# Opening of the gate product: chunk order, and who scales the residual state

## The edit

The scaling of the 16 tiles leaves ScalarE's program and becomes a GpSimd program of its own, in an order that gives chunks 0, 1, 3, 2. All chunk work takes that order. On ScalarE and VectorE, the work of chunks 0 and 1 moves ahead of the split of the fifth gate weight half (`MLATE + 4`), that of chunk 3 behind the fifth's and around the sixth's, and that of chunk 2, the large one, behind the sixth's and around the seventh's.

```diff
-    SCALE_ORDER = [k for kk in range(HK) for k in (kk, HK + kk)]
+    SCALE_ORDER = [0, 8, 1, 9, 6, 14, 7, 15, 2, 10, 3, 11, 4, 12, 5, 13]
+    CHUNK_ORDER = (0, 1, 3, 2)
+    place = CHUNK_ORDER.index
...
-            def prescale(k):
-                act.wait_ge(hlo_done, turn_of(k) + 1)
-                if k >= 6:
-                    act.wait_ge(put[k % NSLOT], 16 * (k // NSLOT + 1))
-                s_.activation(home(k), home(k), ACT.Copy, scale=B.plenw[:, k:k + 1]).then_inc(prescaled, 1)
...
-            for k in (0, 1, 2, 3, 5, 4):
-                second_high(k)
+            second_high(0)
+            second_high(1)
+            second_high(2)
+            second_high(3)
             high(MLATE + 3)
-            for k in SCALE_ORDER[:4]:
-                prescale(k)
+            second_high(5)
             act.wait_ge(ssq_done, 1)
             for x in range(2):
                 last = s_.activation(rstd_ln[:, halves[x]], ssq[x], ACT.Ln, bias=B.eps[:, 0:1], scale=1.0 / D)
             last.then_inc(ln_done, 1)
-            for k in SCALE_ORDER[4:]:
-                prescale(k)
-                if k == 4:
-                    high(MLATE + 4)
+            second_high(4)
...
-            for c in range(4):
-                gate_high(mixed_hi[:, 0:2, g_chunks[c], :], g_raw_both(c), 4 * c + 2)
-                gate_high(mixed_hi[:, 2, g_chunks[c], :], g_raw(1, 0, c), 4 * c + 4)
-                if c == 1:
-                    high(MLATE + 5)
+            gate_highs(0)
+            gate_highs(1)
+            high(MLATE + 4)
+            high(MLATE + 5)
+            gate_highs(3)
             high(MLATE + 6)
+            gate_highs(2)
             act.wait_ge(ln_done, 1)
-            act.wait_ge(t_low, LOW + 5)
+            act.wait_ge(t_low, LOW + 7)
             s_.activation(rstd, rstd_ln, ACT.Exp, scale=-0.5).then_inc(rstd_ready, 1)
...
-                dve.wait_ge(prescaled, (2, 4, 12, 16)[c])
+                dve.wait_ge(prescaled, (2, 4, 16, 8)[c])
...
-            for k in (0, 1, 2, 3, 5, 4):
+            for k in (0, 1, 2, 3):
                 second_low(k)
+            gate_made(0)
             low(MLATE + 3)
-            gate_made(0)
+            second_low(5)
             gate_made(1)
+            second_low(4)
+            gate_low(0, 0)
+            gate_low(0, 1)
             low(MLATE + 4)
-            for c in range(2):
-                gate_low(c, 0)
-                gate_low(c, 1)
-            gate_made(2)
+            gate_low(1, 0)
+            gate_low(1, 1)
             gate_made(3)
             low(MLATE + 5)
-            for c in range(2, 4):
-                gate_low(c, 0)
-                gate_low(c, 1)
+            gate_made(2)
+            gate_low(3, 0)
+            gate_low(3, 1)
             low(MLATE + 6)
+            gate_low(2, 0)
+            gate_low(2, 1)
             scale_plain(0)
             scale_plain(1)
...
+        @block.gpsimd
+        def _(pool):
+            for k in SCALE_ORDER:
+                pool.wait_ge(hlo_done, turn_of(k) + 1)
+                pool.wait_ge(hhi_done, turn_of(k) + 1)
+                pool.wait_ge(squared, KD)
+                if k >= 6:
+                    pool.wait_ge(put[k % NSLOT], 16 * (k // NSLOT + 1))
+                nc.gpsimd.tensor_scalar(home(k), home(k), B.plenw[:, k:k + 1], None, ALU.mult).then_inc(prescaled, 1)
```

More of the change, by code:

```diff
@@ L3169, in gate_keep @@
                 if p == 0:
-                    act.wait_ge(t_low, LOW + 5)
-                    act.wait_ge(t_made, MADE + 11)
+                    act.wait_ge(t_low, LOW + 7)
+                    act.wait_ge(t_made, MADE + 15)
                 else:
@@ L3267, in gate_high, with gate_highs @@
                 s_.activation(dst, src, ACT.Copy).then_inc(t_high, 1)
-            for c in range(4):
-                gate_high(mixed_hi[:, 0:2, g_chunks[c], :], g_raw_both(c), 4 * c + 2)
-                gate_high(mixed_hi[:, 2, g_chunks[c], :], g_raw(1, 0, c), 4 * c + 4)
-                if c == 1:
-                    high(MLATE + 5)
+            def gate_highs(c):
+                gate_high(mixed_hi[:, 0:2, g_chunks[c], :], g_raw_both(c), 4 * place(c) + 2)
+                gate_high(mixed_hi[:, 2, g_chunks[c], :], g_raw(1, 0, c), 4 * place(c) + 4)
+            gate_highs(0)
[3 more added lines that the diff above has]
+            gate_highs(3)
             high(MLATE + 6)
+            gate_highs(2)
             act.wait_ge(ln_done, 1)
-            act.wait_ge(t_low, LOW + 5)
+            act.wait_ge(t_low, LOW + 7)
             s_.activation(rstd, rstd_ln, ACT.Exp, scale=-0.5).then_inc(rstd_ready, 1)
             act.wait_ge(unit_done, MLATE + 6)
-            for c in range(4):
+            for c in CHUNK_ORDER:
                 gate_high(fhi[:, g_chunks[c], HALF:T], g_raw(1, 1, c), 16)
@@ L3431, in gate_made @@
             def gate_made(c):
-                dve.wait_ge(prescaled, (2, 4, 12, 16)[c])
+                n = MADE + 4 * place(c)
+                dve.wait_ge(prescaled, (2, 4, 16, 8)[c])
                 x11, x12, x21, x22 = g_raw(0, 0, c), g_raw(0, 1, c), g_raw(1, 0, c), g_raw(1, 1, c)
@@ L3436, in gate_made @@
                 v.tensor_tensor(x12, x22, x12, ALU.subtract).then_inc(t_made, 1)
-                dve.wait_ge(t_made, MADE + 4 * c + 1)
+                dve.wait_ge(t_made, n + 1)
                 v.tensor_tensor(x22, x22, x11, ALU.subtract).then_inc(t_made, 1)
-                dve.wait_ge(t_made, MADE + 4 * c + 3)
+                dve.wait_ge(t_made, n + 3)
                 v.tensor_tensor(x21, x21, x22, ALU.subtract).then_inc(t_made, 1)
@@ L3443, in gate_low @@
                 order, dst, src, hi = (
-                    (2 * c + 1, mixed_lo[:, 0:2, g_chunks[c], :], g_raw_both(c), mixed_hi[:, 0:2, g_chunks[c], :]),
-                    (2 * c + 2, mixed_lo[:, 2, g_chunks[c], :], g_raw(1, 0, c), mixed_hi[:, 2, g_chunks[c], :]),
-                    (9 + c, flo[:, g_chunks[c], HALF:T], g_raw(1, 1, c), fhi[:, g_chunks[c], HALF:T]))[which]
+                    (2 * place(c) + 1, mixed_lo[:, 0:2, g_chunks[c], :], g_raw_both(c), mixed_hi[:, 0:2, g_chunks[c], :]),
+                    (2 * place(c) + 2, mixed_lo[:, 2, g_chunks[c], :], g_raw(1, 0, c), mixed_hi[:, 2, g_chunks[c], :]),
+                    (9 + place(c), flo[:, g_chunks[c], HALF:T], g_raw(1, 1, c), fhi[:, g_chunks[c], HALF:T]))[which]
                 dve.wait_ge(t_high, LOW + order)
@@ L3452, in scale_plain @@
                 dve.wait_ge(rstd_ready, 1)
-                dve.wait_ge(t_low, LOW + (5, 7, 7, 12)[jj])
+                dve.wait_ge(t_low, LOW + (7, 5, 5, 12)[jj])
                 dve.wait_ge(t_made, MADE + 16)
```

## What the kernel has to compute

```python
def mixer_output(x, m_out, a_out, p, w_out, ple_proj, ple_norm, ple_gate):
    h = x + jnp.concatenate([m_out, a_out.astype(x.dtype)], axis=-1) @ w_out
    gate = jax.nn.sigmoid(rms_norm(h, ple_norm) @ ple_gate)
    return h + gate * (p @ ple_proj)
```

## Where the time went without the edit

| what | value |
|---|---|
| median of 3 runs | 1944.87 us (1936.5 to 1945.85) |
| the profiled execution | 1940.34 us, span 1938.7 us |
| busy over the span: TensorE, VectorE, ScalarE, GpSimd | 1832.7, 1327.5, 995.9, 115.0 us |
| stretch 1760 to 1800 us: TensorE, VectorE, ScalarE, GpSimd busy | 33.14, 31.96, 23.95, 0.00 of 40 us |
| granted TensorE clock in that stretch | 0.91 |
| granted TensorE clock, 1800 to 1900 us | 1.00 |

### Its profile

One profiled execution on the slowest core, in us unless ns is written; L12 is line 12 of the kernel. 1 busy time (PEld: TensorE's weight loads), 2 busy tenths in 40 slices (PEclk: granted clock), 3 DMA queues, 4 the chain that ended last, 5 costly groups with the idle time before them and its releaser, 6 DMA issues. The chain is left out here.

```text
span 1938.7 us, 39005 instructions
## 1 busy us (share of the span) xinstructions
PE 1832.7 (95%) x14415; PEld 1588.2 (82%) x14415; DVE 1327.5 (68%) x2311; ACT 995.9 (51%) x1916; POOL 115.0 (6%) x250
## 2 busy tenths in 40 slices
PE   7999999999999899978999988999998999998998
PEld 7999999999999766666767665666665899998998
DVE  6977778877766455457787764555555668776886
ACT  8555555544443333336787763344433544456554
POOL 0000000000000111100000001212111000000000
PEclk9999999999999999999999998999999999999999
DMA  5345554333476525334444439889886553453653
GB/s 191 123 144 155 158 162 152 110 112 112 132 210 167 194 82 201 139 146 151 153 130 146 164 122 332 311 327 332 322 320 242 206 176 112 147 166 106 211 181 99
DMA packets 165070, 346.30 MB, mean 179 GB/s; under 512 B 36621, under 2 KB 55694, under 8 KB 162322
## 3 DMA queue, kind: packets, MB, share of 16 engines
q1 hardware_dynamic: 151768, 305.53, 47.5%
q0 software_dynamic: 11520, 37.76, 5.3%
q10 hardware_dynamic: 1594, 0.53, 0.1%
HBM read 297.85 MB, written 54.16 MB: 182 GB/s over the span
## 5 line engine op out<-in xcount | busy, mean ns | idle before, releaser
L415 PE MATMUL mm<-x_hi,w_hi 128*128 128x288 f32 x640 | 192.5, 301 | 0.0
L415 PE MATMUL mm<-x_hi,w_lo 128*128 128x288 f32 x640 | 188.4, 294 | 0.0
L415 PE MATMUL mm<-x_lo,w_hi 128*128 128x288 f32 x640 | 188.4, 294 | 0.0
L478 ACT ACTIVATE w_hi<-region 128x1024 fp32r<-128x1024 f32 x96 | 101.5, 1058 | 152.6 <-PE mm L415 97.2
L664 DVE TENSOR_TENSOR w_lo<-region,w_hi 128x1024 fp32r<-128x1024 f32 x96 | 117.1, 1220 | 74.3 <-ACT w_hi L478 73.2
L3322 DVE TENSOR_TENSOR o_w_lo<-wide,o_w_hi 128x1024 fp32r<-128x1024 f32 x98 | 119.7, 1222 | 47.0 <-ACT o_w_hi L3119 46.4
L3119 ACT ACTIVATE o_w_hi<-wide 128x1024 fp32r<-128x1024 f32 x98 | 103.3, 1055 | 76.2 <-PE o_mm L2981 58.7
L415 PE MATMUL mm<-mixed_hi,w_hi 128*128 128x288 f32 x480 | 141.7, 295 | 0.0
L415 PE MATMUL mm<-mixed_lo,w_hi 128*128 128x288 f32 x480 | 141.6, 295 | 0.0
L415 PE MATMUL mm<-mixed_hi,w_lo 128*128 128x288 f32 x480 | 141.3, 294 | 0.0
L1777 DVE TENSOR_TENSOR a_comp_lo<-wide,a_page_hi 128x512 fp32r<-128x512 f32 x144 | 92.7, 686 | 48.6 <-ACT a_page_hi L1771 48.5
(11 more groups left out here) (552 smaller groups left out, 5035.2 us busy)
## 6 DMA issues: line engine op xcount, KB each, us to landing
wide<-pages SPq DMA_DIRECT2D x256, 256.0 KB, 4.9
region<-w_in SPq DMA_DIRECT2D x76, 512.0 KB, 3.6
s_kv<-pages POOLq DMA_DIRECT2D x128, 256.0 KB, 7.8
s_kv<-pages SPq DMA_DIRECT2D x128, 256.0 KB, 7.8
wide<-w_o SPq DMA_DIRECT2D x64, 512.0 KB, 4.2
fresh<-w_in SPq DMA_DIRECT2D x20, 512.0 KB, 3.9
m_state<-state SPq DMA_DIRECT2D x4, 2056.0 KB, 11.1
s_wnd<-win_pages SPq DMA_DIRECT2D x8, 1024.0 KB, 10.6
```

The lines of the kernel that those rows point to most:

```text
L415: last = nc.tensor.matmul(dst, w[:, q % RING, kk, :], f[:, kk, :], start=kk == 0 and i == 0, stop=kk == HK - 1 and i == 2)
L478: s_.activation(whi[:, q % RING], src, ACT.Copy).then_inc(whi_done, 1)
```

## Measured

Run time stayed within half a per cent, up by 0.24%.

The changed kernel took 1947.28 us (median of 12 runs, 1944.62 to 1950.53), the kernel before 1942.8 us in as many runs beside it: a ratio of 1.0024, 95% interval 1.0014 to 1.0033. It is slower by about 4.5 us. The span of the profiled execution went from 1938.7 to 1944.4 us.

The account below looks back on a forecast made before the run. TensorE was taken as the limit, with one hole worth 8.6 us at most; once it closed, the chain to the pairs would limit, leaving about 6 us: 1944.9 - 6 = 1939 us, range 1933 to 1946.

Parts of the forecast that it names:

- the price of a GpSimd tile: Scaling state tiles on GpSimd: 0.96 us per 576 columns, so 16 tiles end near 1760, or near 1766 slowed by VectorE.
- Sharing memory access: Strongest way to a loss: GpSimd scaling beside VectorE over 2.2 us a tile, large chunk some 13 us late, 1951 us.
- The hole that was to close: TensorE's 6.56 us idle in the plain gate tiles, plus about 2 us slow clock; worth 8.6 us at most, closes.
- The chain to the pairs: Last plain gate weight's split to first pair: load, sums, another split, 8.0 us; becomes the limit, pairs about 6 us earlier.

## Review

### Why the prediction was wrong

The time foretold was 1939 us, 1933 to 1946; the measured median is 1947.28 us, slower than before where a gain of 6 us was forecast.

**The step that failed: the price of a GpSimd tile.** It was put at 0.96 us, from a GpSimd copy of 256 columns, so that 16 tiles would end near 1760, or near 1766 if VectorE slowed them. They took 2.03 us each in the mean and ended at 1775.97. The change has a multiply by a per-partition scalar (one number for each row of the tile). By itself, with VectorE idle, it took 1.72 us for 576 columns; the same tiles only copied took 0.89 us at the least and 1.09 us in the mean. The extrapolation over columns held, that from one operation to another did not. No row of the kernel before showed GpSimd doing this very operation, but one stood nearer than the copy, a GpSimd multiply of two 128x256 tiles in an earlier stage:

```profile
L1489 POOL TENSOR_TENSOR m_sgz<-m_sgz,landing 128x256 f32<-128x256 f32 x16 | 11.1, 729 | 0.5 <-DMA landing<-m_norm_w 0.5
```

Carried over columns in the same way, its 729 ns give an estimate of 1.64 us for 576 columns, close to the 1.72 us measured. It has two inputs where the change has one, so the closeness may be partly chance; but it was a multiply.

The Trainium skill, GPSIMD Engine Reference, section Engine selection, calls one-input elementwise work on GpSimd roughly line-rate. Here the copy took 0.89 us at the least, where ScalarE takes 0.68 us a tile; the multiply, at 1.72 us, is 2.5 times ScalarE's time, which does not agree, and the measurement decides.

**This is the main cause of the outcome.** VectorE waited 10.14 us for the 16th tile before it could form the large chunk, the split of the seventh weight half stood behind that chunk, and TensorE stood idle for 6.53 us. With GpSimd only copying the tiles, and the same order and waits, the wait was gone and the kernel took 1939.19 us, 0.9978 of the kernel before; with ScalarE scaling the eight tiles of the large chunk, it took 1935.67 us, 0.9974.

**Sharing memory access.** The prediction named GpSimd slowed by VectorE as the strongest way to a loss, at over 2.2 us a tile and 1951 us. The outcome came by that way's chain, but the slowing was the smaller part: 4.7 us of GpSimd's 32.2 us, less than the 6 us that the prediction allowed for it (1760 to 1766). The multiply's own price was about 12 us over the forecast (16 x 1.717 against 16 x 0.96 us). The 4.7 us are still as much as the kernel lost: by an estimate from these lengths, with no slowing the hole would shrink from 6.53 to about 1.8 us and the kernel would be about level with the one before, not 6 us faster. No run took the slowing alone away while GpSimd multiplied, so this is not shown.

**The hole that was to close.** Before, TensorE stood idle for 6.56 us until VectorE had split the sixth weight half; the prediction had that split done before TensorE asks. That held: it ended at 1765.86 us (foretold near 1763.5), and TensorE went on to it without a wait. In its place a hole came one half later; there the prediction allowed 0 to 2 us, and it was 6.53 us.

**What was not seen.** In the changed kernel the small chunks stand ahead of two splits of state tiles (5 and 4) in VectorE's program and wait for GpSimd; TensorE lost 0.57 and 1.65 us there, and its clock was at half for over 3 us behind them. But these stalls did not set the end: with those two splits put first, the stalls were gone, the hole grew from 6.53 to 10.93 us, and the kernel took 1950.88 us.

**The chain to the pairs.** From the end of the last plain gate weight's split to the first pair the prediction read 8.0 us, and said that this would move as a whole. It did: it was 8.15 us after (1793.23 to 1801.38), and 8.14 us with the large chunk on ScalarE (1778.50 to 1786.64). The pairs behind kept their pace: 143 us to the end in both kernels.

**Order and engine.** The two parts of the change pull against each other. With the new order alone and ScalarE scaling, the kernel took 1938.79 us, 0.9976 of the kernel before (0.9959 to 0.9994; 1943.59 us beside it): most of the gain of 6 us that was forecast is there, and moving all the scaling to GpSimd turned it into a loss of about 4.5 us.

### What to carry to other kernels

Price an operation on an engine by a row of that operation on that engine; where there is none, look through the whole kernel for the nearest kind. Here a GpSimd multiply of another stage would have given 1.64 us, where the copy gave 0.96 and the measurement 1.72 us. When work moves to an engine that was idle, ask what stands in order behind its last result: here one late tile held a chunk, and the chunk held a weight split that had been ready for it for about 17 us (1766.4 to 1783.1). Whether that split, placed ahead of the chunk, would have closed the hole was not tried. And work that fills the idle time of a fast engine (ScalarE, 5.44 us for eight tiles) can be better than an idle slow one.

### What the runs showed of the hardware

GpSimd and VectorE slowed each other, and single instructions show which of them paid. GpSimd's multiply took 1.72 us with VectorE idle and up to 2.88 us beside it. VectorE's 128x288 subtraction took 0.46 us with GpSimd idle, and 1.00 or 0.44 us beside it; the GpSimd tile in work during those two was not slowed (1.715 us).

TensorE's clock did not follow the length of a stall alone. In the changed kernel two stalls of 0.57 and 1.65 us were followed by a granted clock of 0.50, the lower of the two levels, 1.2 GHz. With the large chunk on ScalarE, the same two stalls (0.56 and 1.65 us) were followed by a clock of 1.00, and so was a single stall of 3.04 us with GpSimd copying. Windows behind the second stall, ScalarE doing the large chunk, and behind the single one, GpSimd copying (the number after POOL's busy time is the clock):

```profile
1752.00:1753.00 1.00, 0.40 (x3) 0.43 (x4) 1.00 (x2) 1.00 (x2) 1.00 (x2) 1.00 0.00 0
1753.00:1754.00 1.00, 1.00 (x10) 1.00 (x9) 1.00 (x3) 0.42 (x2) 1.00 (x1) 1.00 0.00 0
```

```profile
1757.70:1759.00 1.30, 1.30 (x10) 1.30 (x11) 1.30 (x3) 0.72 (x2) 1.30 (x2) 1.00 0.00 0
```

Why it fell in the one and not in the others is left open. Holes of over 6 us (6.56, 6.53 and 10.93 us) were followed by a clock of 0.50 in each of the profiles that had one: the kernel before, the changed kernel, and the one with the two splits first.
